# Stick-breaking attention in steps of 256 paired keys, with the logarithms split in every second step

**Profile.** One profiled execution on the slowest core, in us unless ns is written; L12 is line 12 of the kernel. 1 busy time (PEld: TensorE's weight loads), 2 busy tenths in 40 slices (PEclk: granted clock), 3 DMA queues, 4 the chain that ended last, 5 costly groups with the idle time before them and its releaser, 6 DMA issues.

```text
span 3196.5 us, 43055 instructions; the slowest of 8 cores (3177.4 to 3196.5 us)
## 1 busy us (share of the span) xinstructions
PE 2922.6 (91%) x14455; PEld 1273.1 (40%) x14736; DVE 1492.0 (47%) x2000; ACT 1609.7 (50%) x2051; POOL 271.9 (9%) x317
## 2 busy tenths in 40 slices
PE   2999999888888988887999999999999999999998
PEld 1444444333333342222444444444444444444443
DVE  1323323555755755665323324224555546556323
ACT  3411312799898988987313114114574565655112
POOL 1111110000000000000101101101100001001100
PEclk7999999899999999998999999999999999999999
DMA  9685665133233232122565555755454445445653
GB/s 201 89 120 71 84 95 64 14 47 47 40 47 47 41 51 31 27 34 39 68 79 73 75 76 74 95 76 76 60 71 68 67 61 72 65 61 68 126 78 86
DMA packets 324802, 220.81 MB, mean 69 GB/s; under 512 B 24176, under 2 KB 314352, under 8 KB 324592
## 3 DMA queue, kind: packets, MB, share of 16 engines
q0 software_dynamic: 315920, 201.05, 46.3%
q1 hardware_dynamic: 8672, 16.99, 1.7%
HBM read 410.66 MB, written 8.39 MB: 131 GB/s over the span
## 4 chain that ended last, share of the span: by engine, by line
PE 77%; ACT 8%; issue 5%; DVE 5%; DMA 4%; DVEq 0%; POOL 0%; ACTq 0%; POOLq 0%
PE bank L584 77%; ACT sp_sb L817 3%; DMA wslot<-ffn_w_gu 2%; DVE w_sb L1191 1%; ACT E_sb L817 1%; ACT e_sb L817 1%; ACT hT L817 1%; DVE nrm L1034 1%; ACT L817 1%; DVE xT L1039 1%; DMA wslot<-mod_w 1%; DMA wslot<-sb_w_qkv 1%; ACT sg L817 0%; DVE e_sb L1180 0%; DMA wslot<-sb_w_o 0%
## 5 line engine op out<-in xcount | busy, mean ns | idle before, releaser
L584 PE MATMUL bank<-hT,wslot 128*128 128x512 bf16 x6016 | 1364.2, 382 | 46.4 <-DMA wslot<-ffn_w_gu 19.0
L584 PEld LDWEIGHTS bank<-hT,wslot 128*128 128x128 bf16 x6144 | 594.1, 98 | 772.4 <-issue 84.6
L817 ACT ACTIVATE sg<-bank 128x512 f32<-128x512 f32 x352 | 208.7, 595 | 952.0 <-PE bank L584 951.5
L1137 DVE TENSOR_TENSOR actT<-bank,sg 128x512 bf16<-128x512 f32 x352 | 242.3, 690 | 850.1 <-PE bank L584 647.9
L584 PE MATMUL bank<-actT,wslot 128*128 128x512 bf16 x2755 | 616.5, 381 | 4.2 <-ACT ra L817 0.9
L1039 DVE SCALAR_TENSOR_TENSOR xT<-bank,gsc,xT 128x512 f32<-128x512 f32 x576 | 423.0, 748 | 340.6 <-PE bank L584 337.0
L1191 DVE TENSOR_TENSOR w_sb<-e_sb,E_sb 128x1024 bf16<-128x1024 f32 (+2 forms) x320 | 340.4, 1064 | 279.0 <-ACT E_sb L817 276.3
L584 PEld LDWEIGHTS bank<-actT,wslot 128*128 128x128 bf16 x2816 | 276.1, 98 | 335.9 <-issue 8.2
L584 PE MATMUL bank<-sp_sb,cbf 128*128 128x512 bf16 (+3 forms) x1178 | 312.0, 352 | 61.0 <-ACT sp_sb L817 32.5
L817 ACT ACTIVATE E_sb<-bank 128x1024 f32<-128x1024 f32 (+2 forms) x320 | 286.3, 895 | 74.6 <-PE bank L584 72.9
L817 ACT ACTIVATE sp_sb<-e_sb 128x1024 bf16<-128x1024 f32 (+2 forms) x320 | 295.2, 922 | 20.9 <-DVE e_sb L1180 19.2
(11 more groups left out here) (70 smaller groups left out, 1484.3 us busy)
## 6 DMA issues: line engine op xcount, KB each, us to landing
wslot<-ffn_w_gu POOLq DMA_DIRECT2D x176, 512.0 KB, 7.8
wslot<-mod_w POOLq DMA_DIRECT2D x36, 1024.0 KB, 8.6
wslot<-ffn_w_down POOLq DMA_DIRECT2D x32, 1024.0 KB, 9.1
wslot<-ffn_w_down POOLq DMA_DIRECT2D x16, 768.0 KB, 7.4
xT<-x SPq DMA_DIRECT2D x4, 2048.0 KB, 17.6
out<-onT SPq DMA_DIRECT2D x8, 1024.0 KB, 4.6
wxb<-lru_w_in POOLq DMA_DIRECT2D x10, 512.0 KB, 6.4
wgate<-lru_w_in POOLq DMA_DIRECT2D x10, 512.0 KB, 6.9
```

The costliest lines, as they stand in the source:

```text
L584: return h.matmul(out, lhsT=lhsT, rhs=rhs, start=first, stop=final, skip_group_check=skip)
L817: h.activation(out=out, in_=in_, func=func, **kw).then_inc(sig[name].sem, sig[name].mark(key))
L1137: done(h.tensor_tensor(out=actT[:, 2 * pu + cc, cols(t)], in0=banks[2 + n % 2][:], in1=sgs[n % 2][:], op=ALU.mult), "act_set", (*run, n))
```

**Old kernel.**

- time before, median of 3 runs: 3257.03 us (3199.1 to 3409.54)
- the profiled execution's own time: 3198.07 us
- span of its slowest core: 3196.5 us
- TensorE busy: 2922.6 us (91%)
- ScalarE busy: 1609.7 us (50%)
- VectorE busy: 1492.0 us (47%)
- TensorE busy in slices 9 to 18 of 40: mostly 8 tenths
- ScalarE busy in slices 9 to 18 of 40: 8 or 9 tenths

**Computes.**

```
z = q @ k.T                                  # q scaled by 1/8
mask = s_idx[None, :] < t_idx[:, None]       # strictly earlier keys
log_keep = where(mask, log_sigmoid(-z), 0)
later = reverse_cumsum(log_keep) - log_keep  # over the keys after this one
w = where(mask, exp(log_sigmoid(z) + later), 0)
o = w @ v;   y = o @ w_o
```

**Patch.** A step now takes 256 keys, as 128 pairs of neighbours a and b (a the earlier key), so that there are 160 steps. The pair (a, b) lies on one partition, in two halves of the same tile, and k and v are laid out to match. E is formed once for the pair; the weight of a is ea E, and that of b is t E with t = (1 + ea) eb. In even steps VectorE also forms u = t + ea, and since 1 + u = (1+ea)(1+eb), ScalarE takes one logarithm, of 1 + u, for both keys. In odd steps ("split") ScalarE takes the logarithms of 1 + ea and 1 + eb, 2048 elements in a row, and TensorE adds both into the running sum with twice as many matmuls. The diagonal is masked by matmuls that subtract 1e30 from z, and its query columns are cut at multiples of 256 instead of 128. There is now one w buffer and one side-job bank; ScalarE empties q, k, v and o, and VectorE empties the output projection, whose contraction is now 512 long in two rounds instead of 256 long in four. Two side-job places per step replace a running credit, and during attention one weight slot is halved into a place for q and k and a place for v. The diff, cut to its core:

```diff
+LARGE = 1e30
+TOP = 1e37
...
+    large = (j == s).astype(np.float32) * LARGE
+    return np.ascontiguousarray(np.concatenate([ones, negUI, negLs, large], axis=1))
...
-def keyblocks(qc):
-    return list(range(4 * qc + 3, -1, -1))
-
-
 def first_col(qc, kb):
-    return max(0, 128 * (kb - 4 * qc))
-
-
-
-STEPS = [(hg, hp, qc, kb) for hg in range(4) for hp in range(2) for qc in range(NT) for kb in keyblocks(qc)]
+    return max(0, 256 * (kb - 2 * qc))
+
+
+PERIODS = [(hg, hp) for hg in range(4) for hp in range(2)]
+STEPS = [(hg, hp, qc, kb) for hg, hp in PERIODS for qc in range(NT) for kb in range(2 * qc + 1, -1, -1)]
 FIRST = {}
 for _i, (_hg, _hp, _qc, _kb) in enumerate(STEPS):
     FIRST.setdefault((_hg, _hp, _qc), _i)
-LAST = {(hg, hp, qc): FIRST[hg, hp, qc] + 4 * qc + 3 for hg, hp, qc in FIRST}
+LAST = {(hg, hp, qc): FIRST[hg, hp, qc] + 2 * qc + 1 for hg, hp, qc in FIRST}
+
+
+def split(i):
+
+
+    return i % 2 == 1
...
-    qT, kT, vv0, vv1, oT, e0, e1, e2, sp0, sp1, E0, E1, w0, w1 = scratch(
-        ("qT", [128, 2, S], BF16), ("kT", [128, 2, S], BF16), ("vv0", [128, NB, 256], BF16), ("vv1", [128, NB, 256], BF16),
-        ("oT", [128, 2, S], BF16), ("e_sb0", [128, 2, 512], F32), ("e_sb1", [128, 2, 512], F32), ("e_sb2", [128, 2, 512], F32),
-        ("sp_sb0", [128, 2, 512], BF16), ("sp_sb1", [128, 2, 512], BF16),
-        ("E_sb0", [128, 2, 512], F32), ("E_sb1", [128, 2, 512], F32), ("w_sb0", [128, 2, 512], BF16), ("w_sb1", [128, 2, 512], BF16))
-    vv, e_sb, sp_sb, E_sb, w_sb = [vv0, vv1], [e0, e1, e2], [sp0, sp1], [E0, E1], [w0, w1]
+    qT, kT, vv0, vv1, oT, oL, et0, et1, sp0, sp1, w_sb = scratch(
+        ("qT", [128, NT, 512], BF16), ("kT", [128, 2, S], BF16), ("vv0", [128, NB, 256], BF16), ("vv1", [128, NB, 256], BF16),
+        ("oT", [128, 3, S], BF16), ("oL", [128, 2, 512], BF16), ("e_sb0", [128, 2, 2, 512], F32), ("e_sb1", [128, 2, 2, 512], F32),
+        ("sp_sb0", [128, 1, 2, 512], BF16), ("sp_sb1", [128, 2, 2, 512], BF16), ("w_sb", [128, 2, 2, 512], BF16))
+    et2 = gelu[:, :, :].rearrange("p a (b c) -> p a b c", c=512)
+    vv, et, sp_sb = [vv0, vv1], [et0, et1, et2], [sp0, sp1]
+    ug = [nrm[:, 0:2, :], nrm[:, 2:4, :]]
...
+                for ab in (range(2) if parts == 1 else (p,)):
+                    for k in range(KD):
+                        keys = hT[:, k, kb * 256:kb * 256 + 256].rearrange("p (r a) -> p a r", a=2)[:, ab, :]
+                        ins = mm(out[:, ab * 256:ab * 256 + 256], keys, wv[:, k, :], k == 0, k == KD - 1)
...
+        def side(i, where):
+
+            for job, p, done in SIDE[i, where]:
                 if p == 0:
-                    wait_unit(unit)
-                    name, key = out_event(JOBS[n - 3][0]) if n >= 3 else RING_AT_ATTENTION[4 + n]
+                    name, key = out_event(SIDE_BEFORE[job])
                     q.wait_ge(sig[name], key)
...
+                side_part(job, p, {"q": 2, "k": 2, "v": 2, "wo": 1, "mod": 4}[job[0]], banks[7])
...
             def z_mm(i):
                 hg, hp, qc, kb = STEPS[i]
                 c = first_col(qc, kb)
-                q.wait_ge(sig["qkv_set"], ("q", hg, hp, qc))
-                q.wait_ge(sig["qkv_set"], ("k", hg, hp, kb // 4))
-                if i > 0:
-                    q.wait_ge(sig["e_set"], i - 1)
-                for s in range(2):
-                    pr = slice(64 * s, 64 * s + 64)
-                    ins = mm(banks[s][:, c:512], kT[pr, hp, kb * 128:(kb + 1) * 128],
-                             qT[pr, hp, qc * 512 + c:qc * 512 + 512], True, True)
-                ins.then_inc(sig["z_mm"].sem, sig["z_mm"].mark(i))
+                diagonal = kb >= 2 * qc
+                for job in (("q", hg, hp, qc), ("k", hg, hp, kb // 2)):
+                    q.wait_ge(sig[out_event(job)[0]], job)
+                for ab in range(2):
+                    if i > 0:
+                        q.wait_ge(sig["e_set"], (i - 1, ab))
+                    for s in range(2):
+                        pr = slice(64 * s, 64 * s + 64)
+                        ins = mm(banks[2 * ab + s][:, c:512], kT[pr, hp, kb * 256 + ab * 128:kb * 256 + ab * 128 + 128],
+                                 qT[pr, qc, c:512], True, True)
+                    if not diagonal:
+                        ins.then_inc(sig["z_mm"].sem, sig["z_mm"].mark((i, ab)))
+                if not diagonal:
+                    return
+
+                for ab in range(2):
+                    for s in range(2):
+                        if ab == 0:
+                            mm(banks[s][:, c:c + 1], large, negUI[:, 0:1], False, True, skip=True)
+                            ins = mm(banks[s][:, c + 1:c + 255].rearrange("p (a b) -> p a b", b=2), large,
+                                     negUI[:, 1:128].unsqueeze(2).broadcast_to([128, 127, 2]), False, True, skip=True)
+                        else:
+                            ins = mm(banks[2 + s][:, c:c + 256].rearrange("p (a b) -> p a b", b=2), large,
+                                     negUI[:, :].unsqueeze(2).broadcast_to([128, 128, 2]), False, True, skip=True)
+                    ins.then_inc(sig["z_mm"].sem, sig["z_mm"].mark((i, ab)))
 
             def r_mm(i, m, part):
                 hg, hp, qc, kb = STEPS[i]
                 c = first_col(qc, kb)
                 for s in range(2):
-                    ins = mm(banks[2 + s][:, c:512], m, sp_sb[i % 2][:, s, c:512], False, True, skip=True)
+                    for ab in range(2 if split(i) else 1):
+                        ins = mm(banks[4 + s][:, c:512], m, sp_sb[i % 2][:, ab, s, c:512], False, True, skip=True)
                 ins.then_inc(sig["r_mm"].sem, sig["r_mm"].mark((i, part)))
...
                 q.wait_ge(sig["w_set"], i)
-                for s in range(2):
-                    ins = mm(banks[7][64 * s:64 * s + 64, c:512], vv[hg % 2][:, kb, hp * 128 + s * 64:hp * 128 + s * 64 + 64],
-                             w_sb[i % 2][:, s, c:512], False, True, skip=True)
+                for ab in range(2):
+                    for s in range(2):
+                        ins = mm(banks[6][64 * s:64 * s + 64, c:512],
+                                 vv[hg % 2][:, 2 * kb + ab, hp * 128 + s * 64:hp * 128 + s * 64 + 64],
+                                 w_sb[:, ab, s, c:512], False, True, skip=True)
                 ins.then_inc(sig["o_mm"].sem, sig["o_mm"].mark(i))
...
             for i in range(last + 1):
                 q.wait_ge(sig["sp_set"], i)
                 r_mm(i, negUI, "local")
+                side(i, "early")
                 if i > 0:
                     o_mm(i - 1)
                 if i + 2 <= last:
                     z_mm(i + 2)
-                side(i)
+                side(i, "late")
                 q.wait_ge(sig["E_set"], i)
                 if i != LAST[STEPS[i][:3]]:
                     r_mm(i, negLs, "rest")
...
+            def e_op(i, ab):
                 c = first_col(*STEPS[i][2:])
-                q.wait_ge(sig["z_mm"], i)
+                q.wait_ge(sig["z_mm"], (i, ab))
...
+                act(et[i % 3][:, ab, :, c:512], pairs[ab][:, :, c:512], AF.Exp, "e_set", (i, ab), scale=0.125)
...
+                if split(i):
+                    q.wait_ge(sig["e_set"], (i, 1))
+                    act(sp_sb[i % 2][:, :, :, c:512], et[i % 3][:, :, :, c:512], AF.Ln, "sp_set", i, bias=1.0, scale=1.0)
+                else:
+                    q.wait_ge(sig["u_set"], i)
+                    act(sp_sb[i % 2][:, 0, :, c:512], ug[i % 2][:, :, c:512], AF.Ln, "sp_set", i, bias=1.0, scale=1.0)
...
+                act(oblock(hg // 2, (2 * hg + hp) % 4, qc), banks[6], AF.Copy, "o_set", (hg, hp, qc))
...
+            for i in range(n):
+                if i > 0:
+                    side(i - 1, "late")
+                if i > 1 and i - 2 == LAST[STEPS[i - 2][:3]]:
+                    o_out(i - 2)
                 E_op(i)
-                if i + 1 < len(STEPS):
+                side(i, "early")
+                if i + 2 < n:
+                    e_op(i + 2, 0)
+                if i + 1 < n:
                     sp_op(i + 1)
+                if i + 2 < n:
+                    e_op(i + 2, 1)
...
+            def t_op(i):
+
+                c = first_col(*STEPS[i][2:])
+                e = et[i % 3]
+                q.wait_ge(sig["e_set"], (i, 1))
+                if split(i):
+                    q.wait_ge(sig["sp_set"], i)
+                done(h.scalar_tensor_tensor(out=e[:, 1, :, c:512], in0=e[:, 0, :, c:512], scalar=1.0, in1=e[:, 1, :, c:512],
+                                            op0=ALU.add, op1=ALU.mult), "t_set", i)
+
+            def u_op(i):
+
+                c = first_col(*STEPS[i][2:])
+                e = et[i % 3]
+                q.wait_ge(sig["t_set"], i)
...
+                done(h.scalar_tensor_tensor(out=ug[i % 2][:, :, c:512], in0=e[:, 1, :, c:512], scalar=TOP, in1=e[:, 0, :, c:512],
+                                            op0=ALU.min, op1=ALU.add), "u_set", i)
...
```

(189 more changed lines are left out.)

306 lines of the change are left out of this document (135 added, 171 removed).

**After the run.** Run time went up by 1.2%.

The kernel before took 3228.07 us (median of 4 runs), the changed one 3374.18 us (median of 4 runs, 3235.78 to 3558.2). The four runs of the kernel before took 3195.84, 3199.1, 3257.03 and 3409.54 us, those of the changed one 3235.78, 3242.48, 3505.89 and 3558.2 us. In some executions of either kernel the cores of one die show a lower granted clock and take longer, as in the last two of the changed kernel, and every ratio here leaves such executions out. The ratio is 1.0121, with a 95% interval of 1.0079 to 1.0162: the changed kernel is slower by about 39 us of 3199. All of it lies in the attention: from the start of the first w to the end of the last it takes 921 us on the profiled core where it took 884 us (912 to 921 us on the eight cores, where it took 881 to 889), and the other stages keep their lengths.

A forecast was written before the change was run, and what follows sets the result against it. The prediction took a two-step loop through the engines to bound the attention: 557 + 320 + some 20 us make 897 against 884 us, 13 us more on 3199. It forecast 3212 us, range 3120 to 3290 us.

The forecast's parts named there:

- a sum of 897 us: Attention: 557 us for 48 full pairs, 320 us for 32 half-width pairs, some 20 us for output projections, against 884 us.
- its main argument: Attention: by busy time alone it would fall to about 800 us, but the order of work takes this back.
- The busy sum for ScalarE: Attention, two steps of 256 keys: eight units of about 0.93 us instead of twelve, some 7.5 us plus evictions.
- The loop, said to take 11.6 us for a full pair: Attention, loop over two full steps through VectorE, ScalarE and TensorE: 11.6 us against 11.2 us; 48 pairs make 557 us.
- the term of 0.8 us for four output matmuls: TensorE's part of the two-step attention loop: four output matmuls take 0.8 us, at 0.41 us for two.
- VectorE's four operations, said to take 6.2 us: VectorE's part of the two-step attention loop: 2.35 + 1.25 + 1.28 + 1.28 = 6.2 us.
- Half-width pairs, said to take about 10 us: Attention: 32 pairs with a half-width step, at about 10 us each, make 320 us.
- The two terms together: Attention: 557 us for 48 full pairs and 320 us for 32 pairs with a half-width step.
- the output-projection term: Attention: output projections that VectorE empties inside the loop add some 20 us.
- The rival for a slower end: Attention: TensorE waits in order for each side-job eviction, 0.5 us in 160 steps, 3290 us; chance 0.23 slower by over 2%.
- The rival for a faster end: Attention: if the loop is looser, busy sums rule, about 3120 us; chance 0.25 for faster by over 2%.

**Why the prediction was right on the kind of outcome and wrong on its size.**

The prediction was no change within 2%, 13 us slower, by a sum of 897 us for the attention against 884. The kernel became 1.2% slower, about 39 us. The direction of the sum and its main argument held; the size was a third of the measured one. The range was 3120 to 3290 us. The median of all four runs, 3374 us, lies above it, and its two fastest runs, 3236 and 3242 us, lie inside.

**The main cause of the outcome.** The change cut ScalarE's work in the attention by 102 us (788 to 686) but put three of its eight operations and four of VectorE's five into one loop over two steps: w of the odd step, output matmuls, next z, e, double logarithm, second half of e, t and u of the even step, t of the odd step, w. It takes at least 11.31 us for two full steps; the kernel before, with ScalarE back to back, took 11.2 us for the same keys. So there the ScalarE time that was saved turned into waiting, 113 us of it for z ahead of one form of e. If each of the 79 rounds of this loop, called pairs below, took its least (9.76 us where t and u of the even step are of half width), the attention would be some 853 us, 31 us shorter than before. It is 37 us longer instead: side work fell into the same loop, so that the 19 pairs in which VectorE empties output projections are 47 us over their least, and the other 60 pairs are 20 us over. With t of the odd step moved ahead of the even step's t and u, nothing else changed, the attention fell from 921 to 880 us and the ratio from 1.0121 to 1.0014. With the output projections and their emptyings cut to one column on top of that, it fell to 849 us and the ratio to 0.99. With 256 of TensorE's sum matmuls left out instead, the ratio did not fall at all (1.0187).

**Busy sums are no bound here.** The prediction put the attention at 800 us if busy time ruled, and said that the order of work takes that back. That held: the busiest engine after the change has 696 of 926 us. The busy sum for ScalarE was miscounted, though: four e, two E, a short and a double logarithm are nine units of 0.93 us and not eight, some 8.4 us for two steps and not 7.5. The sum of 897 us did not use it.

**The loop, said to take 11.6 us for a full pair, took 11.31.** The list of operations was right. Too long was the term of 0.8 us for four output matmuls; the four take 0.55 us to the next start. VectorE's four operations, said to take 6.2 us, took 5.95 (2.29 for w, 1.22 each for t, u and t), and z took 0.55 us where 0.4 was put. The Trainium skill, on the page "TensorEngine Tiling (Array Packing)", section "Key Properties", says that different tiles of the array work independently and can run matmuls in parallel. The output matmuls of the two heads use 64 columns each, and the trace agrees with it: four of them take 0.55 us to the next start (1353.44 to 1353.99), where four matmuls of 512 columns on the whole array, one after another, take 0.86 us (1357.51 to 1358.37).

**Half-width pairs, said to take about 10 us, took 9.76** at their least. The two terms together were overrated by some 20 us (877 against 855 for 48 and 32 pairs), which hid part of what follows.

**The step that failed is the output-projection term: 20 us predicted, 47 us measured.** The 20 us are about the length of half of the 56 emptyings, 0.75 us each. With emptyings of one column the attention took 901 us, and only 17 of the 47 us came back. The other 30 us are not the emptyings' own length. A part of them is that VectorE, in its order, waits until TensorE has finished the job that it empties, and the loop waits with it: an emptying of 0.22 us still put 1.99 us between u and the odd t, where 1.14 is the least. With the job's matmuls cut to one column too, 22 us stayed, at a lower granted clock; their division is open. Both places of a step lie in the loop, between t and u and between u and the odd t, and in one traced pair even the one ahead of the even w delays the next t by 0.2 us.

**A further 20 us lie in the other 60 pairs, and the sum had no term for them.** They take up to 3 us more than the least, and about half of them take the least itself. TensorE's clock goes with a part of it: the attention's mean granted clock fell from 0.96 to 0.93, and the 23 pairs in which it was lower for a time are 13.5 us over, the other 37 only 6.6 us. Of 126 groups of four full-width output matmuls, 12 ran at the lower of the two levels, 1.2 GHz, and took 1.0 us instead of 0.55, some of them after a wait for w:

```profile
844.23 1.07 PE L627 MATMUL bank<-w_sb,vv 128*64 128x512 bf16 x4 [2.66 <-DVE w_sb L1337]
845.23 1.03 PE L627 MATMUL bank<-qT,kT 64*128 64x512 bf16 x4
```

How much of the 20 us the clock causes was not isolated.

**The rival for a slower end, the one side-job bank and late weights at 0.5 us in every step, did not happen.** TensorE waited 16.5 us in all for emptyings of q, k and v, and 1.5 us for the output projection's, in the 700 us from 700 to 1400; the largest waits in it are for the logarithm, 105 us. **The rival for a faster end, busy sums rule at 3120 us,** was wrong: even with output projections of one column and the odd t first the kernel took 3166 us.

**What to carry to other kernels.**

When work moves from a full engine to one with room, follow one buffer around through all engines and add up the durations until it comes back to its start: no period can be shorter than that loop, whatever the busy sums say, and if it is no shorter than the old period nothing is gained. Here an in-order engine that used to wait for the bottleneck did side work for nothing; once its operations were links of the loop, emptyings of 42 us in all cost 47 us, and shortening them to almost nothing gave back only 17. Within such a loop put first on each engine what is ready first: here one multiplication moved ahead of two others was worth 1.1% of the whole kernel, and leaving off the alternation 1.8%.

**What the runs showed that was not expected.**

Less work on TensorE made the kernel no faster and came with a lower clock. Leaving out 256 sum matmuls in the odd steps took the granted clock of the attention from 0.93 to 0.88. The attention took 922 to 932 us on the eight cores, where it had taken 912 to 921; the ratio went from 1.0121 to 1.0187, with intervals that overlap. The Trainium skill, page "TensorE: Matmul & The Clock Gate", section "What's actually happening", says that "the default state is throttled, and activity releases the throttle". The trace agrees in part: with output projections of one column, output matmuls after an idle time of 2.56 us ran at half rate, at a granted clock of 0.50, but in the changed kernel some ran at full rate after idle times of 3.47 us. In a loop that leaves TensorE idle in each round such a fall of the clock is paid inside the loop.

Four output matmuls of 512 columns, two heads side by side, took 0.55 us to the next start at full clock (1353.44 to 1353.99 in the trace after). In the kernel before two took 0.34 us where nothing held the next one back:

```profile
1422.14 0.41 PE L584 MATMUL bank<-w_sb,vv 128*64 128x512 bf16 x2
1422.48 0.28 PE L584 MATMUL bank<-qT,kT 64*128 64x256 bf16 x2
```

So the second pair costs 0.21 us. Elsewhere in the kernel before 0.39 us stand between the two starts, because z waits there for e, which ends at 1184.46:

```profile
1183.44 1.02 ACT L817 ACTIVATE e_sb<-bank 128x1024 f32<-128x1024 f32 x1
...
1184.21 0.41 PE L584 MATMUL bank<-w_sb,vv 128*64 128x512 bf16 x2
...
1184.60 0.39 PE L584 MATMUL bank<-qT,kT 64*128 64x512 bf16 x2
```
